# A hybrid decoder layer on eight cores: another order of the first loads and first slots

### What does this kernel compute?

```python
def _layer(x, c, C0, n0, m0, buf, pos0, w_ada, b_ada, ...):
    mod = jnp.einsum('bd,de->be', jax.nn.silu(c), w_ada) + b_ada
    sh1, sc1, ga1, sh2, sc2, ga2 = jnp.split(mod[:, None, :], 6, axis=-1)
    hn = _rmsnorm(x, g_pre1) * (1.0 + sc1) + sh1
    z = jnp.einsum('bld,de->ble', hn, w_in)              # q, k, v, o, gates, u
    h, C1, n1, m1 = _mlstm_sequence(qh, kh, vh, logf, igh, C0, n0, m0)
    h = _rmsnorm(h, g_head) * jax.nn.sigmoid(heads(o))   # g_head is folded into w_out's head rows
    p_out, buf1 = _pool_mixer(u, buf, pos0, w_pool, pool_scale)
    mix = jnp.einsum('blm,md->bld', jnp.concatenate([h, p_out], -1), w_out)
    x = x + ga1 * _rmsnorm(mix, g_post1)
    hn2 = _rmsnorm(x, g_pre2) * (1.0 + sc2) + sh2
    f = jnp.square(jax.nn.relu(hn2 @ w_up)) @ w_down
    return x + ga2 * _rmsnorm(f, g_post2), C1, n1, m1, buf1
```

### Which lines change?

- silu(c) on VectorE (the multiplication and the copy of its transpose) comes ahead of everything else of VectorE; TensorE and ScalarE wait for the single constants that they need instead of the last one; GpSimd clears `call` first.
- SP issues six w_ada pieces and the first x tile before the small transfers; `x_s` and `w_pool` come next, and the biases, gate columns and gate biases after the last two w_ada pieces. x tile 1 moves behind w_in's v, the first bounce from behind o to behind q, x tile 2 to right behind k, the second bounce between w_out's pieces 1 and 2.
- The head rows of w_out (pieces 0 and 1) are scaled by ScalarE in slot 0 instead of GpSimd.
- adaLN kinds 2 and 3 are summed over their four pieces in PSUM bank 7, and VectorE reads them once (`mod`) instead of after each piece (`mod_part`). Their places in TensorE's order are spread: kind 2 over slot 0, and the first piece of kind 3 moves within slot 1.
- ScalarE's work for the samples in slots 0 and 1 moves to later in the slot, and the pool history of GpSimd in slot 0 ahead.

```diff
@@ -199,7 +199,7 @@
     PACE = {"g": (0.9, 6.0), "gt": (0.1, 2.0), "v": (1.75, 1.5), "o": (1.75, 1.5), "qk": (1.75, 1.5), "u": (1.75, 1.5), "st": (0.25, 3.0),
-            "kt": (0.25, 4.0), "ro": (1.0, 6.0), "wo": (3.5, 5.0), "hh": (0.25, 1.5), "hT": (0.5, 6.0), "up": (1.8, 1.3), "dn": (14.0, 4.0)}
+            "kt": (0.25, 4.0), "ro": (1.0, 6.0), "wo": (3.5, 5.0), "hh": (0.25, 5.0), "hT": (0.5, 6.0), "up": (1.8, 1.3), "dn": (14.0, 4.0)}
...
@@ -371,16 +371,23 @@
-            bk = take(e, "ada", kind, p)
+            whole = kind < 4
+            if not whole or p == 0:
+                bk = take(e, "ada", kind, b=7) if whole else take(e, "ada", kind, p)
+            else:
+                bk = bank("ada", kind)
             n = ("ada", kind, p)
...
                     ins = e.matmul(bk[32 * g:32 * g + 32, 0:256], lhsT=siluT[:, 2 * p + k, :], rhs=wv[:, k, g * 256:(g + 1) * 256],
-                                   start=(k == 0), stop=(k == 1))
+                                   start=(k == 0 and (p == 0 or not whole)), stop=(k == 1 and (p == 3 or not whole)))
             ins.then_inc(*sig("pe", "used", *n))
-            G.found[("full",) + n] = G.found[("used",) + n]
+            if not whole:
+                G.found[("full",) + n] = G.found[("used",) + n]
+            elif p == 3:
+                G.found[("full", "ada", kind)] = G.found[("used",) + n]
...
@@ -419,6 +426,8 @@
             e.wait_ge(*at("s_ss", which))
+            if which == 0:
+                e.wait_ge(*at("msum"))
             e.matmul(bk[:, 0:1], lhsT=msum[:, :], rhs=sst[:, 0:1], start=True, stop=True).then_inc(*sig("pe", "full", "ssum", which))
...
@@ -493,7 +502,7 @@
         bk = take(e, "silT")
-        e.wait_ge(*at("const", "last"))
+        e.wait_ge(*at("const", "ident"))
         e.wait_ge(*at("sil"))
...
@@ -539,23 +548,25 @@
             gates(i + 1)
-            if i == 0:
-                ada(2, 0); ada(2, 1)
-            else:
+            if i > 1:
                 ada(*late[2 * i - 2][1:])
...
             tm("v", i + 1, 0, 2); tm("v", i + 1, 1, 2)
+            if i == 0: ada(2, 0)
             if i == 1:
...
             if i == 0:
-                ada(2, 2); ada(2, 3)
+                ada(2, 1)
             else:
                 wo(i - 1, 0)
+            if i == 1: ada(*late[0][1:])
             if i >= 3: s_qC(4 * i - 11)
             tm("o", i + 1, 0, 3); tm("o", i + 1, 1, 3)
+            if i == 0: ada(2, 2)
             readout(i, 1)
+            if i == 0: ada(2, 3)
             if 1 <= i < 6:
...
@@ -861,6 +872,14 @@
+        def cast_out(p):
+
+            e.wait_ge(*at("piece", "wout", p))
+            if p == 0:
+                e.wait_ge(*at("ghcol"))
+            e.activation(out=w_out_t[:, 2 * p:2 * p + 2, :], in_=staged(("wout", p), 2), func=AF.Copy, scale=ghcol[:, 0:1]).then_inc(*sig("act", "woutc", p))
+            G.found[("used", "wout", p)] = G.found[("woutc", p)]
+
...
@@ -878,13 +897,13 @@
         e.wait_ge(*at("call"))
-        e.wait_ge(*at("const", "last"))
         small(("sil", 0), sil[:, :], call[:, :], AF.Exp, scale=-1.0)
+        e.wait_ge(*at("const", "one"))
         small(("sil", 1), sil[:, :], sil[:, :], AF.Ln, bias=onec[0:32, :])
         e.activation(out=sil[:, :], in_=sil[:, :], func=AF.Exp, scale=-1.0).then_inc(*sig("act", "sil", 2))
+        row_sums(0)
         e.wait_ge(*at("xs"))
         s_squares(0, xs[:, :])
-        row_sums(0)
         s_root(0)
...
@@ -944,6 +963,22 @@
                 qk_evac(i + 1, p)
+            if i == 1:
+                e.wait_ge(*at("s_wa0"))
+                e.activation(out=sc[:, 5:7], in_=sc[:, 5:7], func=AF.Exp)
+                e.activation(out=sc[:, 7:8], in_=sc[:, 4:5], func=AF.Exp, scale=-2.0).then_inc(*sig("act", "s_wa"))
+            weights(i + 1, 0); weights(i + 1, 1)
+            hh_evac(i, 0)
+            u_evac(i + 1, 0); u_evac(i + 1, 1)
+            hT_half(i + 2, 0)
+            if i == 0:
+                cast_out(0); cast_out(1)
+                evac(("fold", 0), w_out_t[:, 4, :], pair("fold", 0)); evac(("fold", 1), w_out_t[:, 5, :], pair("fold", 1))
+            if i < 6:
+                gate(i + 1)
+            if i:
+                out_sums("wo", i - 1, 1)
+            hh_evac(i, 1)
             if i == 0:
...
@@ -954,21 +989,6 @@
                 ins.then_inc(*sig("act", "vblk"))
-            if i == 1:
-                e.wait_ge(*at("s_wa0"))
-                e.activation(out=sc[:, 5:7], in_=sc[:, 5:7], func=AF.Exp)
-                e.activation(out=sc[:, 7:8], in_=sc[:, 4:5], func=AF.Exp, scale=-2.0).then_inc(*sig("act", "s_wa"))
-            weights(i + 1, 0); weights(i + 1, 1)
-            hh_evac(i, 0)
-            u_evac(i + 1, 0); u_evac(i + 1, 1)
-            hT_half(i + 2, 0)
-            if i == 0:
-                evac(("fold", 0), w_out_t[:, 4, :], pair("fold", 0)); evac(("fold", 1), w_out_t[:, 5, :], pair("fold", 1))
-            if i < 6:
-                gate(i + 1)
-            if i:
-                out_sums("wo", i - 1, 1)
-            hh_evac(i, 1)
...
@@ -1292,6 +1312,10 @@
+        e.wait_ge(*at("sil", 2))
+        e.tensor_tensor(out=sil[:, :], in0=sil[:, :], in1=call[:, :], op=ALU.mult).then_inc(*sig("dve", "sil"))
+        e.wait_ge(*at("full", "silT"))
+        e.tensor_copy(out=siluT[:, :, :].rearrange("p k m -> p (k m)"), in_=bank("silT")[:, 0:256]).then_inc(*sig("dve", "read", "silT"))
         e.wait_ge(*at("const", "last"))
...
@@ -1303,10 +1327,6 @@
         e.tensor_scalar(out=gb[32:36, :], in0=gb[32:36, :], scalar1=-1.0, scalar2=None, op0=ALU.mult).then_inc(*sig("dve", "gb"))
-        e.wait_ge(*at("sil", 2))
-        e.tensor_tensor(out=sil[:, :], in0=sil[:, :], in1=call[:, :], op=ALU.mult).then_inc(*sig("dve", "sil"))
-        e.wait_ge(*at("full", "silT"))
-        e.tensor_copy(out=siluT[:, :, :].rearrange("p k m -> p (k m)"), in_=bank("silT")[:, 0:256]).then_inc(*sig("dve", "read", "silT"))
         e.wait_ge(*at("full", "wpT")); e.wait_ge(*at("pscol"))
...
@@ -1360,22 +1380,22 @@
             gate_scans(i + 1)
-            if i == 0:
-                mod_part(2, 0); mod_part(2, 1)
-            else:
+            if i >= 3:
                 mod_part(*late[2 * i - 2][1:])
...
             head_rows(i, 0)
-            if i == 0: mod_part(2, 2); mod_part(2, 3); s_gates()
+            if i == 0: s_gates()
             if i == 1: s_maxes()
...
             head_sums(i, 1)
-            if 1 <= i < 6: mod_part(*late[2 * i - 1][1:])
+            if i == 0: mod(2)
+            if i == 2: mod(3)
+            if 3 <= i < 6: mod_part(*late[2 * i - 1][1:])
             scale_rows(i + 2, 0); scale_rows(i + 2, 1)
...
@@ -1515,14 +1535,6 @@
-        def cast_out(p):
-            e.wait_ge(*at("piece", "wout", p))
-            if p == 0:
-                e.wait_ge(*at("ghcol"))
-            e.tensor_scalar(out=w_out_t[:, 2 * p:2 * p + 2, :], in0=staged(("wout", p), 2),
-                            scalar1=ghcol[:, 0:1], scalar2=None, op0=ALU.mult).then_inc(*sig("pool", "woutc", p))
-            G.found[("used", "wout", p)] = G.found[("woutc", p)]
-
...
@@ -1534,17 +1546,18 @@
+        e.memset(call[:, :], 0.0).then_inc(*sig("pool", "call0"))
+        e.memset(epsc[:, :], EPS)
+        e.memset(onec[:, :], 1.0).then_inc(*sig("pool", "const", "one"))
         const(e.memset(ident[:, :], 1.0))
-        const(e.affine_select(out=ident[:, :], in_=ident[:, :], pattern=[[-1, 128]], compare_op=ALU.is_equal, fill=0.0, base=0, channel_multiplier=1))
+        e.affine_select(out=ident[:, :], in_=ident[:, :], pattern=[[-1, 128]], compare_op=ALU.is_equal, fill=0.0, base=0, channel_multiplier=1).then_inc(*sig("pool", "const", "ident"))
+        e.wait_ge(*at("const", "ident"))
         const(e.tensor_copy(out=identb[:, :], in_=ident[:, :]), False)
-        e.memset(call[:, :], 0.0).then_inc(*sig("pool", "call0"))
         e.memset(sst[:, :], 0.0)
...
         e.memset(gb[:, :], 0.0).then_inc(*sig("pool", "zeros"))
-        e.memset(epsc[:, :], EPS)
-        e.memset(onec[:, :], 1.0)
         e.memset(gz[:, :], 0.0)
...
@@ -1583,14 +1596,15 @@
             if i == 0:
-                cast_out(0); cast_out(1)
+                history(0)
+            if i == 1:
                 e.wait_ge(*at("woutc", 1))
...
                 residual("wo", i - 1, 0)
-            history(i)
+                history(i)
             if i == 6:
...
@@ -1723,29 +1737,29 @@
         e.dma_start(out=call[0:NM, :], in_=c_all[:, :]).then_inc(*dsig("call", "call"))
-        for k in range(4):
+        for k in range(6):
             ada_first(k)
+        load_x(0)
         e.wait_ge(*at("zeros"))
         quads("xs", "xs", lambda g: xs[32 * g:32 * g + NS, :], lambda g: x_s[:, g * 256:(g + 1) * 256])
-        bias(0); bias(1)
+        e.dma_start(out=wp[:, :, :], in_=w_pool.rearrange("g c d -> c g d")).then_inc(*dsig("wp", "wp"))
+        for k in range(6, 8):
+            ada_first(k)
+        bias(1); bias(0)
```

(20 more changed lines are left out.)

### What does the profiler show before the change?

How to read it: one execution, slowest core, us unless ns; L and a number is a source line. 1 busy time by engine, 2 the same in 40 slices (tenths; PEclk the granted TensorE clock), 3 DMA queues, 4 the chain that set the end, 5 groups by cost and what they waited for, 6 DMA issues and landing times.

```text
span 892.4 us, 17805 instructions; the slowest of 8 cores (873.1 to 892.4 us)
## 1 busy us (share of the span) xinstructions
PE 770.1 (86%) x6169; PEld 533.6 (60%) x6212; DVE 399.6 (45%) x723; ACT 359.5 (40%) x775; POOL 238.6 (27%) x206
## 2 busy tenths in 40 slices
PE   0564867988989998947999999999999999999995
PEld 0242544556465674734788887658577485684862
DVE  0051373455628447494862036224353362643611
ACT  2143555666656666733431144223323233141311
POOL 3100454153343534662655431011110110201101
PEclk9977997999999999978999999999999999999998
DMA  7998866448978668984699815002023041120201
GB/s 216 267 305 239 217 225 210 152 184 120 183 238 269 213 201 257 342 294 172 203 279 291 290 73 190 1 24 74 2 104 86 24 132 36 60 84 24 72 1 48
DMA packets 83477, 142.79 MB, mean 160 GB/s; under 512 B 7002, under 2 KB 50718, under 8 KB 82350
## 3 DMA queue, kind: packets, MB, share of 16 engines
q1 hardware_dynamic: 83390, 141.65, 52.0%
HBM read 120.17 MB, written 21.92 MB: 159 GB/s over the span
## 4 chain that ended last, share of the span: by engine, by line
PE 68%; DMA 10%; DVE 7%; issue 4%; SPq 4%; ACT 4%; POOL 1%; DVEq 0%; ACTq 0%; POOLq 0%
PE ps L587 23%; PE ps L687 18%; PE ps L305 8%; PE ps L659 6%; DMA stg<-w_ada 3%; DMA stg<-w_in 3%; PE ps L311 3%; PE ps L368 2%; PE ps L286 1%; SPq L1644 1%; DMA x1scr<-xq 1%; DMA xn<-x_p 1%; PE ps L380 1%; DVE mixT L1211 1%; DVE hn L1105 1%
## 5 line engine op out<-in xcount | busy, mean ns | idle before, releaser
L687 PE MATMUL ps<-wdn,fT 128*128 128x512 bf16 x750 | 165.6, 379 | 1.1 <-issue 0.2
L706 ACT ACTIVATE rl<-ps 128x512 f32<-128x512 f32 (+1 forms) x136 | 75.1, 553 | 133.1 <-PE ps L587 97.0
L687 PEld LDWEIGHTS ps<-wdn,fT 128*128 128x128 bf16 x768 | 75.1, 98 | 89.3 <-issue 0.2
L1478 POOL TENSOR_TENSOR stg<-stg,ftmp 128x1024 f32<-128x1024 f32 x15 | 35.7, 2383 | 332.6 <-DVE ftmp L1120 332.6
L587 PE MATMUL ps<-hT,wup 128*128 128x256 bf16 (+1 forms) x1024 | 117.6, 276 | 3.9 <-ACT rlE L706 1.6
L1342 DVE TENSOR_TENSOR fT<-rl 128x512 bf16<-128x512 f32 x104 | 86.1, 845 | 65.8 <-ACT rl L706 65.8
L587 PE MATMUL ps<-hTb,wup 128*128 128x256 bf16 x1024 | 113.5, 273 | 0.1
L587 PEld LDWEIGHTS ps<-hT,wup 128*128 128x128 bf16 x1024 | 99.7, 98 | 20.7 <-issue 4.9
L587 PEld LDWEIGHTS ps<-hTb,wup 128*128 128x128 bf16 x1024 | 100.0, 98 | 12.6 <-issue 0.2
L1120 DVE SCALAR_TENSOR_TENSOR ftmp<-ps,stat,GA 128x1024 f32<-128x1024 f32 x31 | 39.8, 1282 | 148.2 <-ACT stat L753 148.1
L305 PE MATMUL ps<-hT,w_in_t 128*128 128x256 bf16 x768 | 93.5, 284 | 12.1 <-ACT w_in_t L716 11.5
(11 more groups left out here) (248 smaller groups left out, 932.7 us busy)
## 6 DMA issues: line engine op xcount, KB each, us to landing
stg<-w_ada SPq DMA_DIRECT2D x24, 1024.0 KB, 10.3
stg<-w_up SPq DMA_DIRECT2D x16, 1024.0 KB, 8.5
stg<-w_down SPq DMA_DIRECT2D x16, 1024.0 KB, 8.8
stg<-w_in SPq DMA_DIRECT2D x10, 1024.0 KB, 15.2
xn<-x_p SPq DMA_DIRECT2D x16, 512.0 KB, 7.5
mub<-muscr SPq DMA_DIRECT2D x16, 512.0 KB, 5.9
xq<-x_p SPq DMA_DIRECT2D x16, 512.0 KB, 8.1
x1scr<-xq SPq DMA_DIRECT2D x16, 512.0 KB, 5.9
```

Of the source, the lines that this page charges most:

```text
L687: ins = e.matmul(pv[:, half * 512:(half + 1) * 512], lhsT=fT[0][:, k, j * 128:(j + 1) * 128], rhs=wdn[:, k, half * 512:(half + 1) * 512], ...
L706: e.activation(out=out, in_=src, func=func, **kws_).then_inc(*sig("act", "read", *group))
L1478: e.tensor_tensor(out=x, in0=x, in1=ftmp[:, j, :], op=ALU.add).then_inc(*sig("pool", "res", tag, i, j))
```

### What were the times without the change?

| | us |
|---|---|
| median of 3 | 891.91 |
| lowest, highest | 888.01, 892.14 |
| the profiled execution, its own time | 894.25 |
| span of its slowest core | 892.4 |
| spans of the cores | 873.1 to 892.4 |
| TensorE busy | 770.1 |
| VectorE, ScalarE, GpSimd busy | 399.6, 359.5, 238.6 |

### What happened to the run time?

About level: a run takes 0.34% less time than it did.

| | before | after |
|---|---|---|
| median us | 891.05 (20 executions) | 886.79 (20 executions) |
| the profiled execution, its own time | 894.25 | 887.34 |
| span of its slowest core | 892.4 | 885.8 |
| mean of its eight cores' spans | 884.0 | 878.0 |

The ratio is 0.9966, 95% interval 0.9952 to 0.9981, so the change makes the kernel 0.34% faster; by the medians it is 4.3 us, where 12 were forecast.

A forecast was written before the change was run, and what follows sets the result against it. The first 90 us were taken as bound by the weight stream and what holds it up, not TensorE. Terms of 5 + 5 + 3 - 1 = 12 us gave 880 us, range 870 to 889.

The forecast's parts named there:

- small losses: Later slots: the only deduction, given no size, from carrying the head's shift to the end.
- silu(c) sooner is worth 5 us of stream: First 31 us: removing VectorE's wait of some 11 us speeds the weight stream; bound 9 us, counted 5.
- The bounce no longer ahead of q: 5 us: Stretch from 60 to 85 us: its 6.0 MB, at 241 GB/s, would take 20 us at 300; gain 5 us.
- x tile 2 sooner: 3 us: Load ahead of w_ada kind 2 and w_out: the 11.40 us wait ends earlier, mostly overlapped by TensorE work; 3 us.
- GpSimd's scaling of w_out was off the chain, so moving it brings nothing and may cost 1 us: Slot 0: GpSimd's 11.29 us becomes some 4.2 us on ScalarE; no gain, perhaps 1 us lost in evictions.
- Later slots keep their order, so the shift should be carried to the end: Later slots: same order, transfers released by the same work, so the 12 us shift lasts, less small losses.
- The PSUM sums save VectorE reads off the chain: adaLN sums: VectorE is saved a few short reads off the chain; no us counted.
- The way to the other side: Slots 0 and 1: k and ScalarE's wait stop TensorE for more than the head gives; 898 us; slower had 0.07.

### Why was the prediction wrong in size?

The kernel became faster by 4.3 us (891.05 to 886.79, ratio 0.9966, 95% interval 0.9952 to 0.9981) where 12 were forecast. Below, a slot is one of the eight stretches in which TensorE works on 256 tokens of the mixer, the head is all that lies ahead of slot 0, and q, k and o are pieces of w_in. The main cause of the outcome: the change gains 13.2 us by slot 3 (mean of the cores, TensorE's start of that slot) and gives 7.2 of them back, because the later groups of work were given other PSUM banks. With nothing changed but the banks of the later slots, set to those of the kernel before, the new kernel runs in 877.5 to 880.9 us, ratio 0.9876 (0.9844 to 0.9908), and the lead of slot 3 lasts to the end.

That this is the size forecast is luck. Of the 12 us, 10 were counted for the head, up to the start of slot 0, and it gave 1.1; slots 0 to 2, where 2 were counted, gave 12.1. These two errors nearly cancel, and the loss of 7.2 us from slot 3 on, put at "small losses", is what is left.

- **"silu(c) sooner is worth 5 us of stream": wrong.** silu(c) is 12.9 us sooner, and slot 0 starts 1.1 us sooner. Moved alone on the kernel before, it left the time at 891.33 us (ratio 1.0004). The step took the low rate of the first 31 us for a consequence of silu(c), but silu(c) alone raised it only from 215 to 222 GB/s in the mean of the cores, where the whole change has 277. It came mostly from the order of the sync queue (SP): from 7.6 to 22.3 us SP issued small transfers one by one, and the fifth piece of w_ada, whose buffer was free, stood behind them. After, six pieces are issued at the start without a wait, and the same small issues make a hole at 31 to 45 us (192 GB/s on the slowest core) instead. The wait for the gate bias did not go either; it went from silu(c) to the scaling of x tile 0, where it ended at 42.0 us. With that wait taken off too, the first gates came 4.4 us sooner and slot 0 only 0.4; with the hole filled as well, the biases came later and slot 0 started at 96.3 us instead of 95.9.
- **"The bounce no longer ahead of q: 5 us": wrong.** The bounce is the decay rows' way to DRAM and back. Their 4 KB writes used to go to an empty queue and took 2.95 us on the slowest core. Behind q's 2 MB they take 10.58 us, SP waits for them, and k's second piece is issued at 74.8 us in the mean (71.4 before). With the bounce alone put back ahead of q, slot 0 starts at 95.8 us instead of 95.9, and the kernel takes 885.96 us (ratio 0.9940). The Trainium skill, "DMA: Bandwidth & Descriptors", section "Queues, rings and completion order", says that on each SDMA engine "descriptors are consumed in ring order"; the trace agrees: the same write takes 10.58 us behind q and 2.95 without it.
- **"x tile 2 sooner: 3 us": about right.** Put back alone it cost 2 to 5 us, by ScalarE's wait for the tile in front of a readout. But slot 0 went from 42.4 to 34.5 us, so the sum left out more than it held. It left out the second bounce, which no longer waits behind 4 MB of w_out and is read back at 115.1 us instead of 127.8, and the later place of w_ada kind 2 in TensorE's order (its wait fell from 2.7 to 0.2 us). With x tile 2, the second bounce and the GpSimd scaling undone together, slot 0 took 45.4 us and the kernel 896.16.
- **"GpSimd's scaling of w_out was off the chain, so moving it brings nothing and may cost 1 us": wrong.** It did not stand in the chain itself, but VectorE's scaling of x tile 2, which did, ran beside it: 5.93 us for one instruction that takes 0.75 in the new kernel. In the mean of the cores the tile's two scalings fell from 6.5 to 1.5 us and TensorE's wait for them in slot 0 from 2.0 us to none; with GpSimd's scaling and the two others put back they took 7.0 us again, and with x tile 2 alone put back 1.5. ScalarE's scaling took 3.92 us, close to the 4.2 estimated.
- **"Later slots keep their order, so the shift should be carried to the end": wrong, and the costliest step.** The order was kept but not the banks: the program gives a PSUM group the bank that its own model says is free first, and the change alters that model (two adaLN kinds fixed in bank 7, a longer assumed life for one kind of group), so every bank behind it is dealt anew. Readouts of slots 3 and 4 then got banks whose adaLN piece VectorE reads later (waits of 4.0 and 2.5 us), and slot 7's last readout waited 12.5 us in the mean for head rows instead of 9.3 for a relu. Slots 3 and 4 grew from 71.1 to 76.2 us together and the stretch from slot 7 to the second token block of the MLP from 57.6 to 60.1. With the banks of before from the end of slot 2 on these came back to 70.9 and 57.4 us. Setting back all banks from slot 2 on brought slots 3 and 4 back in the same way but gave slot 2 a new wait of 6.8 us, and the kernel took 886.70 us. The Trainium skill, "PSUM — Partial Sum Buffer", section "PSUM bank collisions raise a hardware error", has as its rule "Semaphore-guard PSUM by **bank × quadrant** (by bank is the simple version), not by address"; the kernel guards by bank, and by that rule a group pays for whoever last used its bank: the readout of slot 3 waits 4.01 us for a sum that it does not use.
- **"The PSUM sums save VectorE reads off the chain": right as to the reads, and put too low.** VectorE has six instructions fewer. Its busy time fell from 399.6 to 391.3 us on the slowest cores, but most of that is the faster scaling of x tile 2 (7.9 to 1.5 us on these cores). In slot 2 w_out's product no longer waits 2.9 us for such a read, and the slot went from 38.7 to 35.7 us. But the same edit is one of the two that moved the banks.
- **The way to the other side** (k behind the bounce and ScalarE waiting for w_out stop TensorE in slots 0 and 1, 898 us) did not happen: slots 0 and 1 got shorter. The part on k was right, yet q's earlier issue paid for it.

Open: which of the two edits of the bank model costs more, the fixed bank or the longer life, since no run undid one alone (by the program's own model, the kernel after with the old life would still place the readouts of slots 3 and 4 behind those adaLN pieces, and only slot 7's as before); how the rest of slot 0's gain divides between the second bounce and w_out's scaling; and whether slot 0 would start sooner with the bounce taken from ahead of k, which no run did. In every variant of the head slot 0 started between 95.0 and 97.0 us.

### What carries over to other kernels?

A wait that is taken off one instruction is worth what the next wait behind it allows: before counting it, follow the same transfer to its other readers and ask what the issuing queue does in that time, as small issues ahead of a large load hold it as surely as a full buffer. A small round trip to DRAM behind large loads waits for them (10.58 us here instead of 2.95), and ahead of them it holds them up; here the two orders came out even. An engine's long instruction that is off the chain can still slow another engine's instruction that is on it. Where buffers are dealt by a model, an edit early in the program can deal all the later ones anew: compare the banks and their last readers of both programs before believing that later stages are only shifted.

### What did the runs show that was not expected?

- SP spends 0.3 to 1.4 us on most small transfers of the head and, over the cores, 3.2 to 4.6 us before (L1732) and 2.1 to 3.7 us after (L1750) on the 16 bytes of one gate bias; the 16 bytes of the other, issued next, take 0.3. The block of small transfers in the head holds the queue for 14 to 15 us in both kernels.
- VectorE's scaling of half an x tile takes 0.75 us, but 5.93 us beside GpSimd's scaling of w_out's head rows (11.29 us for its two instructions).
- A faster early stage can make a later bank too early: the bank that slot 2's gates had before, given back to them in the new order, made them wait 6.8 us, because it then held w_out's product and VectorE had not read it.
- TensorE's mean granted clock fell while the kernel became faster: 0.956 after against 0.964 before in the mean of the cores of the profiled executions, and in the hole at 31 to 45 us it is 0.50 (the lower level, 1.2 GHz), with TensorE busy 3.65 of 14 us.
